# Four of eight experts moved to 64-token slots in plain fp32, chosen by a ranking on the chip

## What was changed

The experts are ranked by their token counts on the chip; expert 0 always counts as the largest. Slots alternate: a wide one as before, and a narrow one for up to 64 tokens. In a narrow slot nothing is split: TensorE takes plain fp32 weights straight from the ring, with 64 tokens as the stationary operand. Two matmuls write two 64-partition halves of a bank, one for each half of the weight columns. An expert whose tokens exceed its slot (128 or 64) adds a pair of slots, wide and narrow, at the end.

```diff
+CAP_N = 64
 OVER = 3
-SLOTS = N_EXP + OVER
+PAIRS = N_EXP // 2
+SLOTS = 2 * (PAIRS + OVER)
...
+            last = over + (PAIRS - 1)
+            with sp.Fori(0, last) as u:
+                load_narrow(u, u * 2 + 1)
+                load_wide(u, u * 2 + 2)
+            load_narrow(last, last * 2 + 1)
...
+            def load_narrow(u, slot):
+
+                e = sp.value_load(ids[0:1, bass.ds(slot, 1)], min_val=0, max_val=N_EXP - 1)
                 for i, (kind, c, part) in enumerate(order):
-                    sp.wait_ge(lo_ready, e * EQ + (NQ + 4 * (i - RING + 1)))
+                    if i < RING:
+                        sp.wait_ge(lo_ready, u * EQ + (NQ + 4 * (PIECES - RING + i + 1)))
+                    else:
+                        sp.wait_ge(n_used, u * PIECES + (i - RING + 1))
                     load(e, i, kind, c, part)
...
+            def narrow(s):
...
+                pe.wait_ge(n_rows, s + 1)
+                for i, (kind, c, part) in enumerate(order):
+                    whole = part == CHUNKS[c] - 1
...
+                    pe.wait_ge(arrived[i % RING], s * (2 * TURNS) + (TURNS + piece_arrived(i)))
+                    n = D if kind == "down" else CHUNKS[c] * NW
+                    w = ring[:, i % RING, :].rearrange("p (k n) -> p k n", n=n)
+                    for j in range(PIECE // n):
...
+                        for g in range(2):
+                            mm = pe.matmul(dst[g * CAP_N:(g + 1) * CAP_N, 0:n // 2], left,
+                                           w[:, j, g * (n // 2):(g + 1) * (n // 2)], start=first, stop=final)
+                        if j == PIECE // n - 1:
+                            mm.then_inc(n_used, 1)
...
+            with pe.Fori(0, over + PAIRS) as s:
+                wide(s)
+                narrow(s)
...
+                act.wait_ge(n_used, s * PIECES + PIECES)
+                act.wait_ge(gate_taken, s * 2 + 2)
+                act.wait_ge(idx_taken, s * 2 + 2)
+                act.activation(ye[:, 0:NW], bank[4][:, :], ACT.Copy, scale=gate_cur).then_inc(y_ready, 1)
+                next_pair_taken(s, 1)
+                for q in range(AHEAD):
+                    split(s, 1, q)
...
+            link(dve.tensor_tensor(higher, key.unsqueeze(1).to_broadcast(by_e), key.unsqueeze(2).to_broadcast(by_e),
+                                   ALU.is_gt))
+            link(dve.tensor_reduce(rank, higher, AX.X, ALU.add))
+            link(dve.tensor_scalar(narrow_by, rank, PAIRS - 0.5, float(CAP - CAP_N), ALU.is_gt, ALU.mult))
+            link(dve.tensor_tensor(cnt[:, 7, :], cnt[:, 0, :], narrow_by, ALU.add))
+            link(dve.tensor_scalar(cnt[:, 1, :], cnt[:, 7, :], float(CAP) + 0.5, None, ALU.is_gt))
```

More of the change, by code:

```diff
@@ L494, in trunk @@
         gate_t = sb("gate_t", [P, TB, SLOTS + 1])
-        cnt = sb("cnt", [P, 4, N_EXP])
-        ids_f = sb("ids_f", [P, 4])
-        ids = sb("ids", [1, 4], I32)
+        cnt = sb("cnt", [P, 8, N_EXP])
+        ids_f = sb("ids_f", [P, SLOTS + 2])
+        ids = sb("ids", [1, SLOTS + 2], I32)
         cur = sb("cur", [P, TB])
@@ L501, in trunk @@
         idx_next, idx_cur, zero_u = (idx_t[:, i:i + 1] for i in range(3))
-        gates = sb("gates", [P, 6])
+        gates = sb("gates", [P, 7])
+        lower = gates[:, 6:7]
         next_pair, cur_pair = gates[:, 0:2], gates[:, 2:4]
@@ L513, in trunk @@
         ye = h[:, 1, :]
+        n_rowsT = xres[:, 0, 0:NW].rearrange("p (a n) -> p a n", a=4)
+        n_actT = [xres[:, 0, NW:], xres[:, 1, 0:NW]]
+        n_gs = [gsf[:, b * NW:(b + 1) * NW] for b in range(2)]
+        n_y = [y[:, b * NW:(b + 1) * NW] for b in range(2)]
+        key, rank, narrow_by = (cnt[:, i, :] for i in (4, 5, 6))
+        higher = kr[:, :, :].rearrange("p t n -> p (t n)").rearrange("p (e f) -> p e f", e=N_EXP)
+        chosen = kr[:, :, :].rearrange("p t n -> p (t n)").rearrange("p (a b e) -> p a b e", a=PAIRS, b=2)
+        spread = ones[:, :].rearrange("p (t j e) -> p t j e", t=TB, j=N_EXP)
         h_rows = nc.dram_tensor("h_rows", (SEQ, D), F32, kind="Internal").ap()
+        h_halves = h_rows.rearrange("s (b d) -> (s b) d", b=2)
+        out_halves = out[0].rearrange("s (b d) -> (s b) d", b=2)
         router = y[:, 0:KD * N_EXP]
@@ L533, in trunk @@
         e_once = sem("e_once")
+        n_rows = sem("n_rows")
+        n_used = sem("n_used")
+        n_silu = sem("n_silu")
+        n_hidden = sem("n_hidden")
+        n_turned = sem("n_turned")
+        n_actT_ready = sem("n_actT_ready")
+        sorted_ready = sem("sorted_ready")
         h_stored = sem("h_stored")
@@ L551, in trunk, with piece_arrived, n_bank, n_width @@
         X_ADDS = {0: 0, 1: 4, 2: 8, 3: 12}
+        TURNS = 16 * len(order) // RING
+        PIECES = len(order)
+        def piece_arrived(i):
+            return 16 * (uses[i % RING] + i // RING + 1)
+        def n_bank(kind, c):
+            return 1 - c % 2 + 2 * (kind == "up")
+        def n_width(c):
+            return CHUNKS[c] * NW // 2
         block = ctx.enter_context(nc.Block())
@@ L627, in _, with load_wide @@
+            def load_wide(u, slot):
+                e = sp.value_load(ids[0:1, bass.ds(slot, 1)], min_val=0, max_val=N_EXP - 1)
+                for i, (kind, c, part) in enumerate(order):
+                    if i < RING:
+                        sp.wait_ge(n_used, u * PIECES + (PIECES - RING + i + 1))
+                    else:
+                        sp.wait_ge(lo_ready, u * EQ + (EQ + NQ + 4 * (i - RING + 1)))
                     load(e, i, kind, c, part)
             sp.wait_ge(route_ready, 1)
-            over = sp.value_load(ids[0:1, 3:4], min_val=0, max_val=OVER)
@@ L630, in _ @@
[L630 to L641, removed]
+            over = sp.value_load(ids[0:1, OVER_AT:OVER_AT + 1], min_val=0, max_val=OVER)
@@ L642, in _ @@
+            sp.wait_ge(spare_ready, 1)
+            last = over + (PAIRS - 1)
[3 more added lines that the diff above has]
+            load_narrow(last, last * 2 + 1)
+            sp.wait_ge(n_used, last * PIECES + (PIECES - RING + 1))
+            sp.dma_start(ring[:, 0, 0:CAP_N], a["od_e_gate"][0, 0, 0:P, 0:CAP_N]).then_inc(arrived[0], 16)
             sp.wait_ge(x_stored, 16)
@@ L742, in quarter, with turn_halves, wide @@
                 mm.then_inc(quarter_used, 1)
[L744 to L751, removed]
+            def turn_halves():
+                for b in range(4):
+                    mm = pe.transpose(bank[1][:, b * P:(b + 1) * P], he[:, b * P:(b + 1) * P], ident)
+                mm.then_inc(rows_turned, 2)
+            def wide(s):
                 def turn(c):
@@ L780, in experts_pe, with turn @@
                     if kind == "up" and c == NCH - 1:
-                        pe.wait_ge(gathered, s * 16 + 16)
+                        pe.wait_ge(gathered, s * 32 + 16)
+                        turn_halves()
+                    if kind == "gate" and c and whole:
+                        if c == 2:
+                            pe.wait_ge(idx_ready, s * 2 + 2)
+                        turn(c - 1)
+            def narrow(s):
+                def turn(c):
+                    pe.wait_ge(n_hidden, s * NCH + (c + 1))
+                    for b in range(n_width(c) // P):
+                        mm = pe.transpose(bank[6][:, b * P:(b + 1) * P], n_y[c % 2][:, b * P:(b + 1) * P], ident)
+                    mm.then_inc(n_turned, 1)
+                pe.wait_ge(n_rows, s + 1)
+                for i, (kind, c, part) in enumerate(order):
+                    whole = part == CHUNKS[c] - 1
+                    if kind == "down" and part == 0:
+                        if c == 0:
+                            pe.wait_ge(idx_taken, s * 2 + 2)
+                        pe.wait_ge(n_actT_ready, s * NCH + (c + 1))
+                    pe.wait_ge(arrived[i % RING], s * (2 * TURNS) + (TURNS + piece_arrived(i)))
+                    n = D if kind == "down" else CHUNKS[c] * NW
+                    w = ring[:, i % RING, :].rearrange("p (k n) -> p k n", n=n)
+                    for j in range(PIECE // n):
+                        if kind == "down":
+                            tile, row = (j, part) if CHUNKS[c] == 2 else (j % 2, j // 2)
+                            left = n_actT[c % 2][:, tile * P + row * CAP_N:tile * P + (row + 1) * CAP_N]
+                            dst, first, final = bank[4], c == 0 and part == 0 and j == 0, c == NCH - 1 and j == 3
+                        else:
+                            k = 4 * part + j if CHUNKS[c] == 2 else j
+                            left = n_rowsT[:, k % 4, k // 4 * CAP_N:(k // 4 + 1) * CAP_N]
+                            dst, first, final = bank[n_bank(kind, c)], k == 0, k == KD - 1
+                        for g in range(2):
[3 more added lines that the diff above has]
+                            mm.then_inc(n_used, 1)
+                        if kind == "down" and c == NCH - 2 and whole and j == 1:
+                            turn(NCH - 1)
+                    if kind == "up" and c == 1 and whole:
```

(173 more changed lines are left out.)

50 lines of the change are left out of this document (29 added, 21 removed).

## What the kernel has to compute

```python
def swiglu(h, w_gate, w_up, w_down):
    return (jax.nn.silu(h @ w_gate) * (h @ w_up)) @ w_down

def moe_swiglu(h, router, e_gate, e_up, e_down):
    xt = h.reshape(b * s, d)                      # 256 x 1024
    logits = (xt @ router).astype(jnp.float32)    # 256 x 8
    top_vals, top_idx = lax.top_k(logits, TOP_K)  # TOP_K = 2
    w = jax.nn.softmax(top_vals, axis=-1)
    gates = jnp.einsum("nk,nke->ne", w, jax.nn.one_hot(top_idx, N_EXPERTS, dtype=jnp.float32))
    out = jnp.zeros_like(xt)
    for e in range(N_EXPERTS):                    # e_gate[e], e_up[e]: 1024 x 3584, e_down[e]: 3584 x 1024
        out = out + gates[:, e:e + 1] * swiglu(xt, e_gate[e], e_up[e], e_down[e])
    return out
```

## Baseline

| what | value |
| --- | --- |
| time, median of 3 runs | 1396.59 us |
| span of the profiled execution | 1394.5 us |
| TensorE matmuls busy | 1365.5 us, 98% |
| VectorE busy | 1144.4 us, 82% |
| ScalarE busy | 1036.8 us, 74% |
| loads of expert pieces, gate / up / down | 57 / 56 / 56, about 10 us each from issue to landing |
| ScalarE's splits of `w_hi`, idle before them | 129.5 us, all of it ended by a matmul (L798) |
| mean DMA rate over the span, highest in a 7.5 us slice between 400 and 700 us | 308 GB/s, 418 GB/s |
| bytes moved by the software queue (gathers, scatters) and by all | 8.95 MB, 429.01 MB |
| first load of an expert piece that waits for its ring place to come free | issued at 433.61 us |
| last full slice of DMA activity | ends near 1360 us |

### One profiled run, no edit

How to read it: one execution, slowest core, us unless ns; L and a number is a source line. 1 busy time by engine, 2 the same in 40 slices (tenths; PEclk the granted TensorE clock), 3 DMA queues, 4 the chain that set the end, 5 groups by cost and what they waited for, 6 DMA issues and landing times.

```text
span 1394.5 us, 19461 instructions
## 1 busy us (share of the span) xinstructions
PE 1365.5 (98%) x6501; PEld 1125.1 (81%) x6501; DVE 1144.4 (82%) x1451; ACT 1036.8 (74%) x1336; POOL 138.8 (10%) x208
## 2 busy tenths in 40 slices
PE   9989999999899999999999999999999999999997
PEld 7757888888677888888888888888888888888885
DVE  4966555467868998999898899998989989998996
ACT  5676444358867788878878888887887888788786
POOL 0400000002705700000000000000000000000000
PEclk9999999999999999999999999999999999999999
DMA  9707843306557999999999999999999999999980
GB/s 332 279 1 271 309 174 121 102 1 195 213 214 292 374 400 364 388 378 370 387 370 395 356 393 383 371 384 369 389 369 381 390 367 383 380 380 374 372 319 15
DMA packets 132066, 429.01 MB, mean 308 GB/s; under 512 B 4225, under 2 KB 11564, under 8 KB 132028
## 3 DMA queue, kind: packets, MB, share of 16 engines
q1 hardware_dynamic: 129232, 418.50, 79.6%
q0 software_dynamic: 2480, 8.95, 2.5%
q10 hardware_dynamic: 316, 1.07, 0.2%
HBM read 422.21 MB, written 6.29 MB: 307 GB/s over the span
## 4 chain that ended last, share of the span: by engine, by line
PE 66%; issue 5%; DVE 1%; DMA 1%; ACT 1%; POOL 0%; DVEq 0%; POOLq 0%; ACTq 0%
PE bank L796 21%; PE bank L798 21%; PE bank L797 21%; PE bank L756 2%; DMA out_dram<-h,idx_t 0%; PE bank L718 0%; DMA y<-in_od_router_dram 0%; PE bank L704 0%; DVE w_lo L1609 0%; PE bank L1015 0%; PE bank L1006 0%; DVE hT_lo L1602 0%; PE bank L712 0%; PE bank L982 0%; POOL h L2248 0%
## 5 line engine op out<-in xcount | busy, mean ns | idle before, releaser
L1715 DVE TENSOR_TENSOR w_lo<-ring,w_hi 128x1024 fp32r<-128x1024 f32 x544 | 644.3, 1220 | 34.7 <-ACT w_hi L1180 20.8
L1180 ACT ACTIVATE w_hi<-ring 128x1024 fp32r<-128x1024 f32 x544 | 571.1, 1062 | 129.5 <-PE bank L798 129.5
L796 PE MATMUL bank<-w_hi,hT_hi 128*128 128x512 f32 (+3 forms) x1096 | 422.4, 385 | 1.0 <-DVE w_lo L1787 0.6
L798 PE MATMUL bank<-w_lo,hT_hi 128*128 128x512 f32 (+3 forms) x1096 | 419.6, 383 | 0.0
L797 PE MATMUL bank<-w_hi,hT_lo 128*128 128x512 f32 (+3 forms) x1096 | 419.3, 383 | 0.0
L796 PEld LDWEIGHTS bank<-w_hi,hT_hi 128*128 128x128 f32 x1096 | 206.2, 188 | 42.7 <-issue 3.0
L798 PEld LDWEIGHTS bank<-w_lo,hT_hi 128*128 128x128 f32 x1096 | 206.1, 188 | 40.0
L797 PEld LDWEIGHTS bank<-w_hi,hT_lo 128*128 128x128 f32 x1096 | 206.3, 188 | 39.0
L1787 DVE TENSOR_TENSOR w_lo<-ring,w_hi 128x1024 fp32r<-128x1024 f32 (+3 forms) x124 | 140.4, 1142 | 83.7 <-ACT w_hi L1248 83.5
L796 PE MATMUL bank<-w_hi,aT_hi 128*128 128x512 f32 x482 | 191.1, 396 | 0.9 <-DVE aT_lo L1933 0.5
L798 PE MATMUL bank<-w_lo,aT_hi 128*128 128x512 f32 x482 | 188.0, 390 | 0.0
(11 more groups left out here) (338 smaller groups left out, 1170.1 us busy)
## 6 DMA issues: line engine op xcount, KB each, us to landing
ring<-in_od_e_gate_dram SPq DMA_DIRECT2D x57, 2048.0 KB, 9.8
ring<-in_od_e_up_dram SPq DMA_DIRECT2D x56, 2048.0 KB, 10.1
ring<-in_od_e_down_dram SPq DMA_DIRECT2D x56, 2048.0 KB, 9.9
ring<-in_ev_w_gate_dram SPq DMA_DIRECT2D x5, 2048.0 KB, 8.9
ring<-in_ev_w_up_dram SPq DMA_DIRECT2D x5, 2048.0 KB, 13.3
ring<-in_ev_w_down_dram SPq DMA_DIRECT2D x5, 2048.0 KB, 8.0
ring<-in_ev_w_in_dram SPq DMA_DIRECT2D x8, 512.0 KB, 9.7
ring<-in_ev_w_in_dram SPq DMA_DIRECT2D x2, 2048.0 KB, 15.7
```

The costliest lines, as they stand in the source:

```text
L796: pe.matmul(dst, hi, whi, start=first, stop=False)
L798: return pe.matmul(dst, hi, wlo, start=False, stop=final)
L1180: act.activation(e_hi_at[place_of(q)], eights(ring[:, i % RING, j * QUARTER:(j + 1) * QUARTER]), ACT.Copy).then_inc(hi_ready, 1)
L1715: dve.tensor_tensor(e_lo_at[place_of(q)], eights(ring[:, i % RING, j * QUARTER:(j + 1) * QUARTER]), e_hi_at[place_of(q)].bitcast(F32), ALU ...
```

## Expected

TensorE bound the kernel before; loads would bind narrow slots after. First wide slot ends at 548 us, first narrow one takes 90, three more pairs make 681, the drain about 8: 1327 us. Predicted 1328 us, range 1285 to 1375.

## On the chip

Faster: a run takes 5.6% less time than it did.

The changed kernel takes 1317.5 us (median of four runs, 1315.98 to 1319.28) against 1396.41 us for the kernel before on the same chip. The ratio is 0.944, with a 95% interval from 0.9427 to 0.9453: it is 79 us faster.

What follows compares the result with a forecast made beforehand.

Steps and rivals of the forecast that it cites:

- That TensorE was the bound before: Expert stage before the change: TensorE busy in all 80 us of a window, a slot taking about 120 us.
- The cost of a narrow piece on TensorE: Narrow slots: four pairs of two passes a piece, 8 x 0.475 = 3.8 us, so 80 us a slot.
- That the narrow slots become bound by loads: Narrow slots: TensorE's 80 us a slot is below what a transfer needs, at 5.4 us a piece.
- The rate of the loads: Expert stage transfers: 400 GB/s sustained, gathers and scatters using 2.5%, so 5.4 us a piece.
- The sum: Whole kernel: first wide slot ends at 548 us, then 90, three pairs making 681, and about 8: 1327 us.
- The first narrow slot and the end: First narrow slot finds some five pieces landed, takes 90 us; last pieces drain in about 8 us rather than 40.
- More than 64 tokens in a narrow expert: One of four narrow experts overflows, adding a pair of slots, about 227 us: 1554 us; slower in all 0.22.
- A halved clock in the gaps of the narrow slots: Narrow slots: TensorE's clock halves in gaps, 7.6 us a piece; second way to end slower, slower in all 0.22.

## Afterwards

### Why the prediction was right

The main cause of the 79 us: before the change TensorE held every expert slot at 119 us, and the weights came at 379 GB/s, no faster than they were used up. The change takes so much of TensorE's work out of every second slot that the loads of the weights become the bound, at 402 GB/s. With the changed kernel's loads halved in the narrow slots, and TensorE's work as it was, the time fell further, from 1317.5 to 1239.9 us; with half of TensorE's products in those slots left out and all loads kept, it took 1311.3 us, though TensorE was busy 80 us less.

- **That TensorE was the bound before** was read from its busy time (all of each 80 us window) and from splits that waited for matmuls and never for loads. It held: with one of the three products left out of every slot of the kernel before, and nothing else changed, the kernel took 1322.7 us in place of 1396.3. The DMA engines' busy share of about 1 was rightly not taken for a limit; they went from 379 to 404 GB/s in that run.
- **The cost of a narrow piece on TensorE**, put at 8 x 0.475 = 3.8 us from a pass of 128 columns and from two groups that start together, measured 3.65 us. A narrow slot on TensorE was put at 80 us; with its loads halved, so that they no longer bind, it took 76.3 us.
- **That the narrow slots become bound by loads** held: in a later narrow slot TensorE waits for a load in front of most pieces, 0.4 to 2.6 us each, and the slot takes 98 us in place of 76.
- **The rate of the loads**, taken as 400 GB/s from a best slice of 418 and a mean of 379, measured 402 over 740 us. This is the term that the sum hangs on. It was a choice between the two numbers and was not worked out; that it came within 1% is in part luck, since by the prediction's own account 380 would have given 1360 us and 418 would have given 1290.
- **The sum** was 548 us for the end of the first wide slot, 90 for the first narrow one, 3 x 227 for the pairs and 8 for the end. Measured: 550, 86, 3 x 223 and 8, a span of 1314 us. The pairs make most of the difference between the forecast 1328 and the measured 1317.5 us.
- **The first narrow slot and the end** gain because the kernel before always had a ring of loaded pieces in hand, and ended about 40 us behind its last load; the changed kernel ends 12 us behind it. When the first wide slot ends, six pieces of the next slot have landed (the prediction said some five), and when the later wide slots end, three. The first narrow slot uses that lead up (86 us, where later ones take 98), and it is never won back in full.
- **More than 64 tokens in a narrow expert**, the strongest way to a slower kernel at 1554 us, did not come about: 168 expert pieces were loaded, eight slots of 21. That hung on the data; no row read beforehand spoke for or against it.
- **A halved clock in the gaps of the narrow slots**, put at 7.6 us a piece, came about in places only: in two of the four narrow slots two pieces behind a wait of 2.6 us took 8.8 us together in place of 7.1; in another an equal wait changed nothing. The granted clock of the changed kernel is 0.99 of full over the expert stage. It is near, though: with half the products of the narrow slots left out, and so longer gaps, it fell to 0.89 there.

Where the possible gain went: on TensorE alone a pair would take 124.4 + 76.3 = 201 us, as with the loads halved, and it takes 223. Of the other 22 us, 18 to 19 are TensorE's waits for loads in the narrow slot, and in two of the slots nearly 2 are two pieces at a lower clock. Making the wide slots cheaper doesn't bring them back: with two of three products there, the kernel took 1306.0 us, 11.5 us less, of which 6 us came from the first wide slot, while a later pair went only from 223 to 222 us: its wide slot got 7 us shorter and its narrow one 6 us longer.

### What to carry to other kernels

When an engine is the bound at 100% and the loads run just below their best rate, cut its work only as far as that rate: here a sixteenth more throughput (379 to 402 GB/s) and the lead in the ring made nearly all of the gain, and the old kernel with the third product left out, which leaves a part of every sum out, came to nearly the same time (1322.7 us). That the loads can't go faster than 402 to 404 GB/s in some other arrangement is not shown. Read the room of the DMA engines from the best short slices and from whether anything waits for a load, not from their busy share. Alternating light and heavy slots lets a ring of a few pieces even them out (here 7 us saved in the heavy slot came back as 6 in the light one), so price the pair, not the slot.

### What the runs showed of the hardware

The busy share of the DMA engines says little about their limit: 1.00 at 379 GB/s, 1.02 at 402, and 0.88 at 325. The time from issue to landing says more, about 10 us for a 2 MB piece before and 24.3 after, when four to five pieces were under way at any time. The Trainium skill, "DMA: Bandwidth & Descriptors", section "Specifications", names about 358 GB/s as a core's limit from memory. These runs of one core lie above it, 402 to 404 GB/s over 730 us and more and 409 in many slices. Section "Measured" of the Trainium skill's "DMA: Bandwidth & Descriptors" ties that figure to both cores of a memory domain streaming, which no run here shows, and has 425 GB/s for a 16 MB transfer by a core alone, which no run here reached over such a stretch.

In these runs the granted clock fell after gaps. In the kernel with half the products in the narrow slots, TensorE's timeline (start us, us, instruction, idle before) shows equal work of eight passes at different speeds:

```profile
791.24 3.38 PE L863 MATMUL bank<-ring,xres 128*64 128x512 f32 x8 [1.65 <-DMA ring<-in_od_e_down_dram]
818.13 3.59 PE L863 MATMUL bank<-ring,xres 128*64 128x512 f32 x8 [3.18 <-DMA ring<-in_od_e_up_dram]
823.34 1.94 PE L863 MATMUL bank<-ring,xres 128*64 128x512 f32 x8 [1.62 <-DMA ring<-in_od_e_down_dram]
828.37 3.59 PE L863 MATMUL bank<-ring,xres 128*64 128x512 f32 x8 [3.10 <-DMA ring<-in_od_e_down_dram]
```

Busy time and granted clock of the second and fourth of these pieces (the clock is the last number but two):

```profile
818.00:822.00 4.00, 3.59 (x8) 0.77 (x8) 0.23 (x1) 0.00 (x0) 0.00 (x0) 0.57 1.02 409
828.00:832.00 4.00, 3.59 (x8) 0.77 (x8) 0.00 (x0) 0.00 (x0) 0.00 (x0) 0.57 1.05 387
```

After idle times of 3.18 and 3.10 us the pieces ran at about half the clock, 1.2 of 2.4 GHz, and took 3.59 us; after 1.62 us the piece took 1.94. The gap just in front of a piece doesn't settle it alone: after 1.65 us the first of these pieces took 3.38 us.

In the changed kernel the same shows behind the longest wait in a narrow slot, where two pieces (32 passes) took 8.79 us, and at the start of a wide slot. Lines of TensorE, each time with the busy times and clock of the stretch behind them:

```profile
803.06 8.79 PE L863 MATMUL bank<-ring,xres 128*64 128x512 f32 x32 [2.58 <-DMA ring<-in_od_e_gate_dram]
803.00:807.00 4.00, 3.94 (x12) 1.32 (x14) 0.00 (x0) 0.00 (x0) 0.00 (x0) 0.59 1.03 410
639.58 0.52 PE L893 MATMUL bank<-w_hi,hT_hi 128*128 128x512 f32 x1 [3.77 <-DVE w_lo L1863]
640.75 0.63 PE L893 MATMUL bank<-w_hi,hT_hi 128*128 128x512 f32 x1
641.18 0.63 PE L894 MATMUL bank<-w_hi,hT_lo 128*128 128x512 f32 x1
639.60:643.30 3.70, 3.70 (x9) 2.89 (x10) 3.33 (x3) 2.47 (x3) 0.00 (x0) 0.54 1.05 364
```

In another narrow slot the piece behind an equal wait of 2.59 us took its usual 3.65 us, at a granted clock of 1.00. After 3.77 us of waiting for the first splits, the first products come 0.43 us apart rather than the 0.23 of later ones. That wide slot takes 124.9 us rather than the 119.1 of before. The loads bind the pair, so little of this is lost: 7 us less in a wide slot, with its third product left out, made the pair only 1.1 us shorter.
